# Who makes the low parts of the first expert's weights: a split between GpSimd and VectorE, or VectorE alone

## The chip, the core and the metric

The kernel runs on one core of a Trainium2 chip. A core has TensorE (matmuls, called PE in the profile), VectorE (DVE), ScalarE (ACT), GpSimd (POOL) and SyncE (SP), which here only issues DMAs; each runs its own list of instructions in order, and they wait for one another on semaphores. The metric is the device time of one execution in microseconds (us); lower is better.

## The reference, cut to what matters

One step of a model with 2048 prompt tokens and 64 sample tokens, 1024 wide: a mixer layer, a layer norm, and then a mixture of 16 gated-MLP experts of which each token uses two, and a second layer norm. The change lies at the start of the experts:

```
u2   = x * (1 + sc2) + sh2
g    = argmax(u2 @ w_group + b_group)            # one of 4 groups
e    = top_k(u2 @ w_route + b_route within g, 2) # two of its 4 experts, softmax weights
h    = silu(u2 @ w_gate[e]) * (u2 @ w_up[e])     # 1024 -> 256
y    = sum over the two e of weight[e] * (h @ w_down[e])
x    = layer_norm(ALPHA * x + (1 + g2) * y)
```

## The kernel before, in words

**Products in three pieces.** Every float32 matmul of the large products is made of three fast ones. An operand is split into a high part (a rounded copy, made by ScalarE) and a low part (the operand minus its high part, a subtraction of two tensors in SBUF). `split_product` (L1697 to L1699) multiplies high by high, high by low and low by high. An expert's weights are 128 x 6144 numbers: four parts of 1024 columns for gate and up (`GU_PARTS`) and two for down (`DN_PARTS`). `w_hi` counts the high parts that are ready and `w_lo` the low parts; TensorE waits for `w_lo` before it multiplies by them, and SyncE waits for it before it loads the next expert over the raw ones.

**Slots.** Tokens are sorted by expert into 48 slots of up to 128 rows. The sorting is done by VectorE with one-hot matrices and some matmuls, and ends with two increments of `idx_ready`: at the first (L1432) the token numbers of all slots are there, at the second (L1439) the slots' experts. Then, for each slot, GpSimd fetches the rows with an indirect DMA (`gather`, L651 to L655), TensorE transposes them (`turn_x`), ScalarE and VectorE take the high and low part out of PSUM (`x_evac`, L924 and L1513), TensorE multiplies by gate and up (`gate_up`), VectorE multiplies the two (`hidden`, L1524), TensorE transposes (`turn_h`), VectorE takes the low part (`hT_evac`, L1528), and TensorE multiplies by down. During the first slot of an expert the parts of the next expert are made (`split_next`, L919 on ScalarE, L1506 on VectorE); it reads the number of that expert from a register loaded from SBUF (`next_expert`, L1499).

**The first expert** is split apart from the others. ScalarE makes its six high parts in `first_hi` (L893): three as soon as the weights have landed and three after the exponentials of the routing. The low parts are shared out: GpSimd makes parts 0 and 1 early, while VectorE sorts; VectorE makes parts 2 and 3 behind `weights` (ten small instructions, L1450 to L1460, which work out the routing weights); GpSimd makes parts 4 and 5 (L639) behind the first two gathers. GpSimd counts its own on a semaphore `w0_lo`, and VectorE passes this on to `w_lo` with two tiny writes.

**VectorE's order before**, from the second `idx_ready` on: `weights`, parts 2 and 3, the wait for GpSimd's parts 0 and 1, three register loads, `x_evac(0)`, `hot_weights` (three products of 1632 elements, L1466 and L1468), `hidden(0)`, `x_evac(1)`, `hT_evac(0)`, the wait for GpSimd's parts 4 and 5, `slot_rows` and `slot_weights` (fourteen small instructions, L1472 to L1490), `split_next` for expert 1, `hidden(1)`, `x_evac(2)`. `slot_weights` raises `wgt_ok`, which ScalarE waits for before it makes the high parts of expert 1.

**TensorE's order** (unchanged): `turn_x(0)`, `gate_up(0)`, `turn_x(1)`, `turn_h(0)`, the matmuls that sort the routing weights (after `hotw_ready` of `hot_weights`), `gate_up(1)`, `turn_x(2)`, `down(0)`, `turn_h(1)`, `gate_up(2)` and so on. All orders are written out by hand.

Of the kernel before, what the change touches and what calls it, by code (L numbers as in the profile page):

```python
# [23 lines left out]
SPLIT = 1024  # L24
GU_PARTS, DN_PARTS = GU // SPLIT, DN // SPLIT
E_PARTS = GU_PARTS + DN_PARTS
# [2 lines left out]
PARTS = 2 * W_IN + 2 * KD * C  # L29
OUT_EARLY = 6  # L30
ROUTE = ((0, 4), (4, 8), (8, 12), (12, 17))
FIRST_DVE = (2, 4)
FIRST_HI = 3
ARENA = 21168
NR = NGR + NE
# [14 lines left out]
ALU = mybir.AluOpType  # L50
ACT = mybir.ActivationFunctionType
F32 = mybir.dt.float32
# [41 lines left out]
def build(nc, A):  # L94
    with ExitStack() as ctx:
        def sb(name, shape, dt=F32):
            return ctx.enter_context(nc.sbuf_tensor(name, shape, dt))
# [32 lines left out]
        def at(off, *shape):  # L130
            return place(arena, off, *shape)

        def part_at(off, *shape):
            return place(parts, off, *shape)
# [49 lines left out]
        w_hi, w_lo = part_at(0, 2, WE), part_at(2 * WE, 2, WE)  # L184
        xT_hi, xT_lo = part_at(4 * WE, KD, P), part_at(4 * WE + KD * P, KD, P)
        hT_hi, hT_lo = (part_at(4 * WE + 2 * KD * P + n * F, F // P, P) for n in range(2))
        w_raw = [at(n * WE, WE) for n in range(2)]
# [81 lines left out]
        spare = sb("spare", [1, 2])  # L269
# [9 lines left out]
            prj_copied out_mm out_evac out_stored out_s_stored w_out_in tiles_in tiles_s_in rt_in yTt0 yTt1 xres0  # L279
            xres1 mix_ready mix_used var_ready sd_ready z_norm u2_ready x1_ready x1_st0 x1_st1 u2_st0 u2_st1 u2T_mm  # L280
            u2T_ok rt_mm rt_ok m_ready rank_mm rank_used hot_part hot_one w_exp w_expd hot_ready idx_mm idx_ready w_raw0 w_raw1 xg0 xg1 xgT_mm
            w_hi w_lo w0_lo xT_hi_ok xT_lo_ok gu_mm sil_ok hid_ok hT_mm hT_hi_ok hT_lo_ok dn_mm y_act y_dve ys0 ys1
            fin_in fin_s_in dump_in g2_in wgt_ok hotw_ready wslot_mm dst_ok yr0 yr1 w_now_ok fvar_ready fsd_ready frs_ready fnorm
            fg_ok fb_ready fb_mm fo_act fo_pool fo_ok fo_stored""".split()}
        pair_in = sem("pair_in")
# [257 lines left out]
        def _(pool):  # L543
            o = Order(pool, S["pool_order"])
# [87 lines left out]
            x1_tile(NT - 2, 1, NT // 2 - 1)  # L632


            def first_lo(n):

                cols = slice(n * SPLIT, (n + 1) * SPLIT)
                pool.wait_ge(S["w_hi"], n + 1)
                pool.tensor_tensor(w_lo[:, 0, cols], w_raw[0][:, cols], w_hi[:, 0, cols].bitcast(F32),  # L639
                                   ALU.subtract).then_inc(S["w0_lo"], 1)  # L640

            for n in range(FIRST_DVE[0]):
                first_lo(n)
            pool.wait_ge(S["idx_ready"], 1)
            for b, n in ((0, NT // 2 + 1), (1, NT // 2)):
                pool.wait_ge(S[f"u2_st{b}"], 16 * n)
# [2 lines left out]
            def gather(s, b):  # L649

                o.did(pool.tensor_copy(tok_now[b][:], tok_i[:, ds(s, 1)]))  # L651
                o.wait()

                pool.tensor_tensor(spare[0:1, 1:2], ones[0:1, 0:1], ones[0:1, 0:1], ALU.mult)
                pool.indirect_dma_start(out=xg[b], out_offset=None, in_=u2_d,  # L655
                                        in_offset=bass.IndirectOffsetOnAxis(ap=tok_now[b][:, 0:1], axis=0)).then_inc(S[f"xg{b}"], 16)
# [15 lines left out]

            gather(0, 0)
            gather(1, 1)
            for n in range(FIRST_DVE[1], E_PARTS):
                first_lo(n)
            for n in range(2, 6):
                pool.wait_ge(S["xgT_mm"], 2 * n - 2)
                gather(n, n % 2)
# [337 lines left out]
        def _(dve):  # L1017
            o = Order(dve, S["dve_order"])
# [422 lines left out]
            def first_lo(n):  # L1441

                cols = slice(n * SPLIT, (n + 1) * SPLIT)
                dve.wait_ge(S["w_hi"], n + 1)
                o.did(dve.tensor_tensor(w_lo[:, 0, cols], w_raw[0][:, cols], w_hi[:, 0, cols].bitcast(F32), ALU.subtract))

            def weights():

                dve.wait_ge(S["w_expd"], 2)
                o.step(dve.tensor_reduce(g_sum, g_gap, axis=AX, op=ALU.add))  # L1450
                o.step(dve.tensor_scalar(w_sum, e_gap, ALPHA, ALPHA, ALU.mult, ALU.add))
                o.step(dve.tensor_tensor(g_sum, g_sum, w_sum, ALU.mult))
                o.step(dve.reciprocal(wgt[:, 0, :], g_sum))
                o.step(dve.tensor_tensor(wgt[:, 1, :], wgt[:, 0, :], e_gap, ALU.mult))
                w_flat, rest = wgt[:].rearrange("p k t -> p (k t)"), wgt_rest[:].rearrange("p k t -> p (k t)")
                o.step(dve.tensor_copy(wgt_b[:, 0, :], w_flat))
                o.step(dve.tensor_tensor(rest, w_flat, wgt_b[:, 0, :], ALU.subtract))
                o.step(dve.tensor_copy(wgt_b[:, 1, :], rest))
                o.step(dve.tensor_tensor(rest, rest, wgt_b[:, 1, :], ALU.subtract))
                o.step(dve.tensor_copy(wgt_b[:, 2, :], rest))  # L1460

            def hot_weights():

                by_piece = lambda v: by_tok(wgt_b[:, v, :].rearrange("p (k t) -> p k t", k=2), SLOTS)
                for v in range(2):
                    o.did(dve.tensor_tensor(hot_b[:, :, :, v, :], one_hot, by_piece(v), ALU.mult))  # L1466
                o.wait()
                dve.tensor_tensor(one_hot, one_hot, by_piece(2), ALU.mult).then_inc(S["hotw_ready"], 1)  # L1468

            def slot_rows():  # L1470

                o.step(dve.tensor_scalar(in_sample, tile_of, 16.0, None, ALU.is_ge))  # L1472
                o.did(dve.tensor_tensor(used, used, in_sample, ALU.subtract))
                o.did(dve.scalar_tensor_tensor(token, tile_of, float(P), r_sum, ALU.mult, ALU.add))
                o.step(dve.tensor_scalar(spread, iota_s[:], 0.0, part_i[:, 0:1], ALU.mult, ALU.add))
                o.step(dve.tensor_scalar(spread, spread, float(NTOK), None, ALU.add))
                o.step(dve.tensor_tensor(token, token, spread, ALU.subtract))
                o.step(dve.tensor_tensor(token, token, used, ALU.mult))
                o.did(dve.tensor_tensor(dst_i[:, 0, :], token, spread, ALU.add))
                o.step(dve.tensor_scalar(row, in_sample, -4096.0, 4096.0, ALU.mult, ALU.add))  # L1480
                o.step(dve.tensor_tensor(row, row, r_sum, ALU.add))
                dve.scalar_tensor_tensor(dst_i[:, 1, :], of_k, 2.0, row, ALU.mult, ALU.add).then_inc(S["dst_ok"], 1)
                dve.wait_ge(S["dst_ok"], 1)
# [13 lines left out]
            def next_expert(s):  # L1497

                return dve.value_load(slot_ei[0:1, 1, ds(s, 1)], min_val=0, max_val=NE - 1)  # L1499
# [9 lines left out]
            def x_evac(s):  # L1509
                for h in range(2):  # L1510
                    k = slice(4 * h, 4 * h + 4)
                    dve.wait_ge(S["xT_hi_ok"], 2 * s + h + 1)
                    dve.tensor_tensor(xT_lo[:, k, :], bank[h][:, :].rearrange("p (k n) -> p k n", n=P),  # L1513
                                      xT_hi[:, k, :].bitcast(F32), ALU.subtract).then_inc(S["xT_lo_ok"], 1)
# [11 lines left out]
            def hT_evac(s):  # L1526
                dve.wait_ge(S["hT_hi_ok"], s + 1)
                dve.tensor_tensor(hT_lo[:, :, :], bank[4][:, 0:F].rearrange("p (k n) -> p k n", n=P),  # L1528
                                  hT_hi[:, :, :].bitcast(F32), ALU.subtract).then_inc(S["hT_lo_ok"], 1)
# [12 lines left out]
                                             ALU.mult, ALU.mult).then_inc(S["y_dve"], 1)  # L1542


            weights()
            for n in range(*FIRST_DVE):
                first_lo(n)
            o.wait()
            dve.wait_ge(S["w0_lo"], FIRST_DVE[0])
            dve.memset(spare[0:1, 0:1], 0.0).then_inc(S["w_lo"], GU_PARTS)  # L1550
            dve.wait_ge(S["idx_ready"], 2)
            slots = [next_expert(s) for s in range(3)]
            x_evac(0)
            hot_weights()
            hidden(0, 0, first=True, weigh=False)
            x_evac(1)
            hT_evac(0)
            dve.wait_ge(S["w0_lo"], FIRST_DVE[0] + E_PARTS - FIRST_DVE[1])
            dve.memset(spare[0:1, 0:1], 0.0).then_inc(S["w_lo"], DN_PARTS)
            slot_rows()  # L1560
            slot_weights()
            slot_weight(0, 0)
# [9 lines left out]
            with dve.Fori(1, SLOTS // 2 - 1) as j:  # L1572
                for b in range(2):
                    s = 2 * j + 1 + b
                    slots = [next_expert(s - 1), next_expert(s)]
# [6 lines left out]
            s = SLOTS - 1  # L1582
# [439 lines left out]
```

## Time and profile before

| what | value |
|---|---|
| median of 3 runs | 1323.35 us (1321.33 to 1324.0) |
| the profiled execution, its own time | 1318.6 us |
| its span, first to last instruction | 1316.9 us |
| mean granted clock of TensorE over the span | 0.926 of full speed |
| busy share of the span, TensorE / VectorE / ScalarE / GpSimd | 88% / 71% / 41% / 40% |

Times in the trace are counted from the start of the span. The experts' stage begins at about 750 us and ends at about 1236 us. The profiled execution took 4.75 us less than the median of the timed runs, so differences are taken within the trace and set against the median.

### The profile page before, as it was taken

What the parts mean: (1) busy time and instruction counts of PE and PEld (TensorE: products, weight loads), DVE (VectorE), ACT (ScalarE), POOL (GpSimd) and SP (SyncE); (2) the same over time, 40 slices, a digit from 0 to 9 for tenths busy, and PEclk for the clock granted to TensorE, in tenths of its full rate; (3) what the DMA queues carried; (4) which work ended last, traced back from release to release, by engine and by line L of the source; (5) the groups of instructions that cost most, each with busy time, mean ns of one, the idle gap of its engine ahead of it and who ended that gap; (6) DMA issues with size and microseconds to landing.
All of it is one profiled execution on the core that took longest, in us unless ns stands there. A gap on an engine that the chain in (4) does not pass through costs nothing. (4 is left out here: it accounts for less than half of the span.)

```text
span 1316.9 us, 23159 instructions
## 1 busy us (share of the span) xinstructions
PE 1165.1 (88%) x6515; PEld 947.7 (72%) x6516; DVE 931.1 (71%) x1936; ACT 543.6 (41%) x923; POOL 526.0 (40%) x539
## 2 busy tenths in 40 slices
PE   4789999999998988999996289999999999999457
PEld 0269988998897867888885267787877777788311
DVE  2665988988898796678988976557675666543284
ACT  0354445435444532222221334456555554433253
POOL 1402122202211217665561425455564464444276
PEclk9779999999998989999997589999999999999755
DMA  9704033113302463453444558878998887564475
GB/s 322 282 1 152 18 126 127 64 64 127 127 14 98 139 227 129 144 176 133 140 151 150 185 178 225 226 223 206 268 268 242 228 217 206 136 127 90 98 293 207
DMA packets 106195, 215.15 MB, mean 163 GB/s; under 512 B 18091, under 2 KB 67759, under 8 KB 103187
## 3 DMA queue, kind: packets, MB, share of 16 engines
q1 hardware_dynamic: 85004, 163.14, 35.8%
q0 software_dynamic: 20736, 50.89, 17.3%
q10 hardware_dynamic: 415, 0.63, 0.2%
q8 instruction: 21, 0.34, 0.1%
q14 instruction: 19, 0.16, 0.0%
HBM read 153.93 MB, written 85.96 MB: 182 GB/s over the span
## 5 line engine op out<-in xcount | busy, mean ns | idle before, releaser
L1697 PE MATMUL bank<-parts 128*128 128x256 f32 (+2 forms) x1616 | 568.4, 352 | 35.0 <-DVE parts L1513 19.4
L1699 PE MATMUL bank<-parts 128*128 128x256 f32 (+2 forms) x1616 | 551.9, 342 | 0.0
L1698 PE MATMUL bank<-parts 128*128 128x256 f32 (+2 forms) x1616 | 551.4, 341 | 0.0
L1697 PEld LDWEIGHTS bank<-parts 128*128 128x128 f32 x1616 | 308.2, 191 | 83.1 <-issue 39.6
L1699 PEld LDWEIGHTS bank<-parts 128*128 128x128 f32 x1616 | 307.6, 190 | 35.3
L1698 PEld LDWEIGHTS bank<-parts 128*128 128x128 f32 x1616 | 308.4, 191 | 31.3
L586 POOL TENSOR_TENSOR arena<-arena 128x256 f32<-128x256 f32 (+1 forms) x36 | 26.9, 750 | 302.7 <-DVE h_last L1190 210.2
L1648 PE MATMUL bank<-ident,arena 128*128 128x128 f32 (+3 forms) x792 | 120.1, 285 | 21.5 <-DMA arena<-u_d,tok_now 6.4
L1648 PEld LDWEIGHTS bank<-ident,arena 128*128 128x128 f32 (+3 forms) x792 | 96.1, 148 | 52.2 <-issue 9.9
L944 ACT ACTIVATE arena<-bank,w_now 128x512 f32<-128x512 f32 x96 | 66.2, 689 | 126.2 <-PE bank L1699 73.5
L1506 DVE TENSOR_TENSOR parts<-arena,parts x90 | 104.8, 1220 | 13.4 <-ACT parts L919 13.4
L1541 DVE SCALAR_TENSOR_TENSOR arena<-bank,w_now,arena 128x512 f32<-128x512 f32 x96 | 69.2, 749 | 49.7 <-PE bank L1699 49.7
L919 ACT ACTIVATE parts<-arena x90 | 88.7, 1058 | 4.4 <-DVE slot_w L1490 4.4
L668 POOL DMA_INDIRECT z_d<-arena,dst_now x48 | 82.7, 1723 | 18.0 <-issue 18.0
L752 ACT ACTIVATE arena<-bank,proj_b 128x256 f32<-128x256 f32 x64 | 30.4, 476 | 142.5 <-PE bank L1699 140.1
L618 POOL TENSOR_TENSOR arena<-arena 128x1024 f32<-128x1024 f32 x16 | 52.6, 3285 | 49.5 <-ACT arena L854 49.5
L1513 DVE TENSOR_TENSOR parts<-bank,parts 128x512 fp32r<-128x512 f32 x96 | 61.8, 685 | 9.4 <-ACT parts L924 7.3
L929 ACT ACTIVATE arena<-bank 128x256 f32<-128x256 f32 x48 | 18.5, 386 | 113.8 <-PE bank L1699 112.6
L1124 DVE RECIPROCAL arena<-arena 128x256 f32<-128x256 f32 (+1 forms) x36 | 58.3, 1620 | 1.2
L670 POOL DMA_INDIRECT ysamp_d<-arena,dst_now x48 | 53.3, 1110 | 14.6 <-issue 14.6
L662 POOL COPY dst_now<-dst_i 128x2 int32 (+1 forms) x48 | 8.7, 181 | 125.3 <-ACT arena L944 125.2
L655 POOL DMA_INDIRECT arena<-u_d,tok_now x48 | 53.9, 1123 | 9.1 <-issue 9.1
(286 smaller groups left out, 1580.1 us busy)
## 6 DMA issues: line engine op xcount, KB each, us to landing
arena<-in_w_gate SPq DMA_DIRECT2D x16, 1024.0 KB, 5.8
arena<-in_w_up SPq DMA_DIRECT2D x16, 1024.0 KB, 11.0
arena<-in_w_down SPq DMA_DIRECT2D x16, 1024.0 KB, 13.4
arena<-in_w_ada SPq DMA_DIRECT2D x14, 1024.0 KB, 5.7
ada_arena<-in_w_ada SPq DMA_DIRECT2D x8, 1024.0 KB, 17.8
arena<-in_x_prompt SPq DMA_DIRECT2D x8, 1024.0 KB, 7.0
yT_d<-arena SPq DMA_DIRECT2D x16, 512.0 KB, 5.1
arena<-yT_d SPq DMA_DIRECT2D x16, 512.0 KB, 4.9
```

What stands on the lines that cost most here:

```text
L655: pool.indirect_dma_start(out=xg[b], out_offset=None, in_=u2_d, in_offset=bass.IndirectOffsetOnAxis(ap=tok_now[b][:, 0:1], axis=0)).then_i ...
L668: pool.indirect_dma_start(out=z_d, out_offset=bass.IndirectOffsetOnAxis(ap=dst_now[b][:, 0:1], axis=0), in_=y_sb[b], in_offset=None, compu ...
L919: act.activation(part(w_hi, e & 1, n), raw_part(e & 1, n), ACT.Copy).then_inc(S["w_hi"], 1)
L944: act.activation(y_raw[b][:, 512 * h:512 * h + 512], bank[5 + h][:, :], ACT.Copy, scale=w_now[b][:, 0:1]).then_inc(S["y_act"], 1)
L1124: o.step(dve.reciprocal(q_t[:, 0:n], q_t[:, 0:n]))
L1506: dve.tensor_tensor(part(w_lo, e & 1, n), raw_part(e & 1, n), part(w_hi, e & 1, n).bitcast(F32), ALU.subtract).then_inc(S["w_lo"], 1)
L1513: dve.tensor_tensor(xT_lo[:, k, :], bank[h][:, :].rearrange("p (k n) -> p k n", n=P), xT_hi[:, k, :].bitcast(F32), ALU.subtract).then_inc( ...
L1541: dve.scalar_tensor_tensor(y_sb[b][:, cols], bank[5 + h][:, :], w_now[b][:, 0:1], g2_row[:, cols], ALU.mult, ALU.mult).then_inc(S["y_dve"], 1)
L1648: return pe.transpose(out, in_, ident[0:rows, 0:rows])
L1697: pe.matmul(out, x_hi, w_hi, start=start, stop=False)
L1698: pe.matmul(out, x_hi, w_lo, start=False, stop=False)
L1699: return pe.matmul(out, x_lo, w_hi, start=False, stop=stop)
```

## The change

VectorE makes all six low parts of the first expert, and GpSimd makes none. Parts 0 to 3 come directly behind the second `idx_ready`, ahead of `x_evac(0)`; `weights` comes behind `x_evac(0)`; parts 4 and 5 come behind `hT_evac(0)`; the three register loads come last, behind them and ahead of `slot_rows`. Each subtraction counts on `w_lo` itself, so the semaphore `w0_lo` and the two tiny writes go.

```diff
-FIRST_DVE = (2, 4)
 ...
 @block.gpsimd
-            def first_lo(n):
-
-                cols = slice(n * SPLIT, (n + 1) * SPLIT)
-                pool.wait_ge(S["w_hi"], n + 1)
-                pool.tensor_tensor(w_lo[:, 0, cols], w_raw[0][:, cols], w_hi[:, 0, cols].bitcast(F32),
-                                   ALU.subtract).then_inc(S["w0_lo"], 1)
-
-            for n in range(FIRST_DVE[0]):
-                first_lo(n)
             pool.wait_ge(S["idx_ready"], 1)
 ...
             gather(0, 0)
             gather(1, 1)
-            for n in range(FIRST_DVE[1], E_PARTS):
-                first_lo(n)
 ...
 @block.vector
                 dve.wait_ge(S["w_hi"], n + 1)
-                o.did(dve.tensor_tensor(w_lo[:, 0, cols], w_raw[0][:, cols], w_hi[:, 0, cols].bitcast(F32), ALU.subtract))
+                dve.tensor_tensor(w_lo[:, 0, cols], w_raw[0][:, cols], w_hi[:, 0, cols].bitcast(F32),
+                                  ALU.subtract).then_inc(S["w_lo"], 1)
 ...
+            for n in range(GU_PARTS):
+                first_lo(n)
+            dve.wait_ge(S["idx_ready"], 2)
+            x_evac(0)
             weights()
-            for n in range(*FIRST_DVE):
-                first_lo(n)
-            o.wait()
-            dve.wait_ge(S["w0_lo"], FIRST_DVE[0])
-            dve.memset(spare[0:1, 0:1], 0.0).then_inc(S["w_lo"], GU_PARTS)
-            dve.wait_ge(S["idx_ready"], 2)
-            slots = [next_expert(s) for s in range(3)]
-            x_evac(0)
             hot_weights()
             hidden(0, 0, first=True, weigh=False)
             x_evac(1)
             hT_evac(0)
-            dve.wait_ge(S["w0_lo"], FIRST_DVE[0] + E_PARTS - FIRST_DVE[1])
-            dve.memset(spare[0:1, 0:1], 0.0).then_inc(S["w_lo"], DN_PARTS)
+            for n in range(GU_PARTS, E_PARTS):
+                first_lo(n)
+            slots = [next_expert(s) for s in range(3)]
             slot_rows()
```

## Rows read from the trace of the kernel before

**Rows 1.** The page: each engine's busy time, share of the span, instructions.
```profile
PE 1165.1 (88%) x6515; PEld 947.7 (72%) x6516; DVE 931.1 (71%) x1936; ACT 543.6 (41%) x923; POOL 526.0 (40%) x539
```

**Rows 2.** Waits of PE, 780 to 1245 us: total us, times, longest.
```profile
PE bank L1697 <- DVE parts L1513: 12.1, 14, 1.1
```

**Rows 3.** Timeline of DVE, the sorting: start, us, instruction.
```profile
729.88 1.62 DVE L1393 TENSOR_TENSOR ada_arena<-ada_arena,iota 128x272 f32<-128x272 f32 x1
...
732.01 1.72 DVE L1395 TENSOR_SCALAR ada_arena<-ada_arena 128x16 f32<-128x16 f32 x1
733.77 0.42 DVE L1396 TENSOR_TENSOR ada_arena<-lt,ada_arena 128x256 f32<-128x256 f32 x1
...
747.98 0.23 DVE L1439 TENSOR_TENSOR slot_ei<-ada_arena 128x48 int32<-128x48 f32 x1
```

**Rows 4.** Timeline of POOL, 728 to 759 us.
```profile
728.82 4.89 POOL L639 TENSOR_TENSOR parts<-arena,parts 128x1024 fp32r<-128x1024 f32 x2 [26.54 <-ACT parts L893]
...
747.97 1.17 POOL L655 DMA_INDIRECT arena<-u_d,tok_now  x1 [0.19 <-issue]
...
750.80 4.66 POOL L639 TENSOR_TENSOR parts<-arena,parts 128x1024 fp32r<-128x1024 f32 x2
...
755.66 1.15 POOL L654 TENSOR_TENSOR spare<-ones 1x1 f32<-1x1 f32 x1
756.97 1.79 POOL L655 DMA_INDIRECT arena<-u_d,tok_now  x1 [0.16 <-issue]
```

**Rows 5.** Timeline of DVE, the first slots.
```profile
750.25 5.26 DVE L1460 CAST wgt_b<-wgt_rest 128x34 bf16<-128x34 f32 x1
755.54 2.36 DVE L1445 TENSOR_TENSOR parts<-arena,parts 128x1024 fp32r<-128x1024 f32 x2
...
760.18 1.29 DVE L1513 TENSOR_TENSOR parts<-bank,parts 128x512 fp32r<-128x512 f32 x2 [2.11 <-issue]
761.39 3.62 DVE L1466 TENSOR_TENSOR arena<-arena,wgt_b 128x1632 bf16<-128x1632 bf16 x2
...
769.41 0.42 DVE L1524 TENSOR_TENSOR arena<-arena,bank 128x256 f32<-128x256 f32 x1 [2.52 <-ACT arena L929]
...
771.26 0.42 DVE L1528 TENSOR_TENSOR parts<-bank,parts 128x256 fp32r<-128x256 f32 x1
...
776.65 4.63 DVE L1506 TENSOR_TENSOR parts<-arena,parts  x4 [1.79 <-ACT parts L919]
...
781.59 1.28 DVE L1513 TENSOR_TENSOR parts<-bank,parts 128x512 fp32r<-128x512 f32 x2
```

**Rows 6.** Timeline of DVE, a later slot with two register loads.
```profile
840.15 0.15 DVE L1495 COPY w_now<-slot_w 128x1 f32 x1 [1.04 <-issue]
```

**Rows 7.** Timeline of ACT: high parts of the first expert; of the first rows.
```profile
745.31 2.93 ACT L893 ACTIVATE parts<-arena 128x1024 fp32r<-128x1024 f32 x3
...
754.54 0.60 ACT L924 ACTIVATE parts<-bank 128x512 fp32r<-128x512 f32 x1 [0.26 <-PE bank L1648]
```

**Rows 8.** Timeline of PE: starts after idle time.
```profile
464.08 0.77 PE L1697 MATMUL bank<-parts 128*128 128x512 f32 x1 [6.12 <-DVE parts L1145]
...
752.57 1.94 PE L1648 MATMUL bank<-ident,arena 128*128 128x128 f32 x8 [6.42 <-DMA arena<-u_d,tok_now]
761.81 0.79 PE L1697 MATMUL bank<-parts 128*128 x1 [7.30 <-DVE parts L1513]
...
783.21 0.49 PE L1697 MATMUL bank<-parts 128*128 x1 [1.04 <-DVE parts L1513]
```

**Rows 9.** Windows, PE alone: stretch, length, busy, PEclk, DMA share, GB/s.
```profile
460.00:462.00 2.00, 0.00 (x0) 0.77 0.33 133
...
466.00:468.00 2.00, 2.00 (x7) 0.53 0.90 272
```

**Rows 10.** Windows, all engines: stretch, length, PE, PEld, DVE, ACT, POOL busy, PEclk, DMA share, GB/s.
```profile
764.50:766.00 1.50, 1.50 (x7) 1.24 (x6) 1.47 (x2) 0.00 (x0) 0.00 (x0) 0.88 0.05 11
```

**Rows 11.** Timeline of SP's queue: the load of expert 2.
```profile
771.92 0.39 SPq L463 DMA_DIRECT2D arena<-in_w_gate  x1
```

More of the change, by code:

```diff
@@ L281, in build @@
             u2T_ok rt_mm rt_ok m_ready rank_mm rank_used hot_part hot_one w_exp w_expd hot_ready idx_mm idx_ready w_raw0 w_raw1 xg0 xg1 xgT_mm
-            w_hi w_lo w0_lo xT_hi_ok xT_lo_ok gu_mm sil_ok hid_ok hT_mm hT_hi_ok hT_lo_ok dn_mm y_act y_dve ys0 ys1
+            w_hi w_lo xT_hi_ok xT_lo_ok gu_mm sil_ok hid_ok hT_mm hT_hi_ok hT_lo_ok dn_mm y_act y_dve ys0 ys1
             fin_in fin_s_in dump_in g2_in wgt_ok hotw_ready wslot_mm dst_ok yr0 yr1 w_now_ok fvar_ready fsd_ready frs_ready fnorm
```

## The prediction

> **What bounds the kernel now.** I read the page first: TensorE is busy 88% of the span [rows 1]. Then its waits in the experts' stage: from 780 us to the end of that stage its largest wait, for `x_evac`, sums to 12.1 us in 14 pieces of at most 1.1 us [rows 2]. So from the third slot on TensorE hardly waits, its work is not touched by the change, and whatever moves the start of `gate_up(2)` moves the end by as much. The question is therefore only: by how much does `gate_up(2)` (783.21 us) [rows 8] move? The timelines of the engines from 728 to 784 us answer it. VectorE works there almost without a break, and three things stand out: two tiny instructions in the sorting and one tiny cast that are far too long [rows 3, 5], and TensorE idle for 7.30 us before `gate_up(0)` [rows 8].
>
> **Step 1, GpSimd's parts 0 and 1 go: the sorting gets 2.7 us shorter.** GpSimd's pair runs from 728.82 to 733.71, so its two ends are near 731.3 and 733.7 [rows 4]. L1393 on VectorE ends at 731.50 after 1.62 us and L1395 at 733.73 after 1.72 us, each right behind one of these ends, while L1396, which starts when the pair is over, takes 0.42 us for 256 elements [rows 3]. I read this as VectorE held up by GpSimd's subtractions. Alone, L1393 with 272 elements should take about 0.44 (an estimate from L1396) and L1395 with 16 at most the 0.23 of L1439 with 48 [rows 3]: 1.18 + 1.49 = 2.7 us saved. VectorE and what answers to it set this stretch, so both `idx_ready`, ScalarE's last three high parts and the first gather move forward by 2.7. The second `idx_ready` is then at 748.21 - 2.7 = 745.5 [rows 3].
>
> **Step 2, the front of the chain to `gate_up(0)`: 5.7 us more.** Before, VectorE's ten-instruction `weights` ends in a cast of 34 columns that lasts 5.26 us, until 755.51, as long as GpSimd's parts 4 and 5 (750.80 to 755.46) [rows 4, 5]. Then come 2.36 us for two subtractions and 2.11 us of idle time, the three register loads, and `x_evac(0)` ends at 761.47 [rows 5], though ScalarE's high part was there at 755.14 [rows 7]. After: four subtractions at 2.36 / 2 = 1.18 us [rows 5], 745.5 + 4.7 = 750.2. The high parts that they need end by 748.24 - 2.7 = 745.5 [rows 7], so nothing is waited for. The transposes start at 752.57 - 2.7 = 749.9 [rows 8], ScalarE's second high part ends at 755.14 - 2.7 = 752.4, and the second half of `x_evac(0)`, 1.29 / 2, ends at 753.1 [rows 5, 7]. VectorE is free by then: the four are hidden behind the gather and the transposes. Without that cover they would cost their 4.7. `gate_up(0)` started 0.34 behind `x_evac(0)` [rows 5, 8], so it starts at 753.4, 8.4 earlier.
>
> **Step 3, what now stands behind `x_evac(0)`.** `weights` without the stall: from 748.21 to 750.25 for nine instructions [rows 3, 5], with the tenth some 2.25 us. `hot_weights`: two products in 3.62, a third alike, 5.45 [rows 5]. VectorE is through at 753.1 + 2.25 + 5.45 = 760.8. `hidden(0)` needs `gate_up(0)`; before it came 7.60 us behind its start (769.41) [rows 5, 8], so it comes at 761.0. The cover holds, with 0.2 us to spare: a longer `weights` or `hot_weights` would count in full, a faster `gate_up(0)` would gain nothing. `hT_evac(0)` ends at 771.68 - 8.4 = 763.3 [rows 5].
>
> **Step 4, what VectorE takes over: 3.9 us given back.** Behind `hT_evac(0)` come parts 4 and 5, 2.36, and the three register loads. Their price lies between 1.04 us, the idle time left by two loads behind a subtraction that still runs [rows 6], and the 2.11 of the three before [rows 5]. I take three halves of 1.04, 1.56, since here too a subtraction runs ahead of them. Queued behind on VectorE are `slot_rows` and `slot_weights`; `wgt_ok` waits for these, ScalarE's high parts of expert 1 for `wgt_ok`, VectorE's low parts (four in 4.63 from 776.65) for those, and then come `hidden(1)` and `x_evac(2)` (781.59) [rows 5], on which `gate_up(2)` waits [rows 8]. None of this has slack: before, `gate_up(2)` was waiting for `x_evac(2)`. So `gate_up(2)` moves by -8.4 + 2.36 + 1.56 = -4.5 us, to 778.7; by the bounds of the loads -5.0 to -3.9. TensorE's own work ahead of it is 8.4 earlier, so this is where the gain goes: the stall moves from ahead of `gate_up(0)` to ahead of `gate_up(2)`.
>
> **Step 5, the clock: 1.5 us given back.** TensorE's idle time before `gate_up(2)` grows from 1.04 [rows 8] by 8.4 - 4.5 = 3.9 to about 4.9 us, with two transposes in it. After work that ended at 464.08 - 6.12 = 457.96 [rows 8], 0.77 granted in the 2 us from 460 means that the clock went from 2.4 to 1.2 GHz 3.1 us later, and 0.53 from 466 to 468 that it rose at 467.9, 3.8 us after the restart [rows 9]. In the stretch of the change 0.88 from 764.5 to 766 puts the rise at 764.9, 3.05 us after `gate_up(0)` began [rows 8, 10]. Half the work of a low stretch is lost. I take 3.05 / 2 = 1.5, with bounds 0 (it doesn't fall) and 3.8 / 2 = 1.9. What the Trainium skill ("TensorE: Matmul & The Clock Gate", Part 1) says, that the slow clock is the resting state and activity lifts it, speaks against the new idle time; by that rule the sum is that of the forecast, -3.0, and without it -4.5. The trace agrees with it at 461.1 us.
>
> **At nothing.** The two tiny writes and `w0_lo` sat in the stretch that step 2 replaces. SyncE's load of expert 2 (771.92) [rows 11] starts when `w_lo` is 6, now behind parts 4 and 5, at 763.3 + 2.4 = 765.7: earlier, and nobody waits for it. GpSimd's other gathers get no later than TensorE needs them.
>
> **The gather beside the subtractions.** The first gather's DMA instruction starts at 747.97, beside L1439 at 747.98 [rows 3, 4], and directly behind L1439 the four subtractions begin. Beside the pair of before, GpSimd's one-element write at 755.66 took 1.15 us, until the first subtraction was over and not the second, and the DMA instruction at 756.97 took 1.79, against 1.17, and outlived the second (757.90) by 0.86 [rows 4, 5]. So GpSimd waits for one subtraction and gets in between two. I take 0, since it asks while the tiny L1439 runs; the bounds are one subtraction, 1.1 us, and all four, 4.7. "GPSIMD Engine Reference" of the Trainium skill (8. Key points) says that GpSimd shares its way into SBUF with VectorE's instructions that have two SBUF inputs; by that the four subtractions speak against the change, and the sum would be between -3.0 and the third rival's +1.7. The trace agrees, with the 1.79.
>
> **Sum.** -2.7 - 5.7 + 2.36 + 1.56 + 1.5 = -3.0 us. The profiled execution, 1318.6 us, would take 1315.6. It lies 4.75 under the median of 1323.35; the same 3.0 off the median gives 1320.3, 0.23% less. A measurement can tell about 0.2%, 2.65 us, so the forecast lies just beyond that line.
>
> **Rivals.**
> First, *the clock holds*, or falls so late that `gate_up(2)` runs fast: -4.5, with cheap loads -5.0: 1318.8 to 1318.3. For it: the fall above came 3.1 us after the work and the new gap is cut in two by the transposes. Against: 4.9 us in all is more than 3.1. Chance 0.16.
> Second, *faster, but too little to tell*: the loads cost 2.11 and the clock 1.9 (-2.0, 1321.3), or the gather loses one subtraction (-1.9, 1321.4), or both (-0.8, 1322.5). 0.30. Beside it, *the sorting gets no shorter*, if L1393 and L1395 were slow for another reason: -0.3, 1323.0. The ends in step 1 speak against it. 0.06.
> Third, *slower: the gather starves*. If GpSimd got the port only behind all four, the first rows would come 4.7 later: -3.0 + 4.7 = +1.7, 1325.0, and with loads of 2.11 and a clock of 1.9 +2.7, 1326.0. It decides from 3.0 us on, that is when GpSimd is passed over by three subtractions. For it: they now run without a break. Against: the write at 755.66, let in after one. 0.12, of which 0.08 beyond 0.2%.
> The forecast itself has 0.36. Faster by over 0.2%: 0.36 + 0.16 = 0.52. Within: 0.30 + 0.06 + 0.04 = 0.40. Slower: 0.08.
>
> **Range.** 1317.8 to 1324.0: from half a microsecond under the first rival's bound over the second to just short of the starved gather.
>
> **What would show it.** Right: L1393 and L1395 at some 0.4 and 0.2 us; the cast L1460 at 0.2; `gate_up(0)` near 753.4 and hardly any idle time between `x_evac(0)` and `hidden(0)` on VectorE; TensorE idle some 4.9 us ahead of `gate_up(2)`, at half the clock as it starts, near 778.7. Wrong: a first L655 of 2 us and more (the third rival), L1393 still at 1.6, a granted clock of 1.00 throughout `gate_up(2)` (the first), or a new wait for GpSimd or a DMA later.

## The result, and the profile after

The changed kernel took 1312.98 us (median of 6 runs, 1310.66 to 1320.23) against 1322.12 (6 runs, 1319.02 to 1324.0): a ratio of 0.9942 (95% interval 0.9916 to 0.9969), by which it is some 7.7 us faster; the two medians lie 9.1 us apart. The forecast was 3.0 us less, with a range down to 5.5 us less. Its sign was right and its size too small. Two further timings of the same kernel gave 0.9965 (0.9946 to 0.9984) and 0.9934 (0.9908 to 0.9960).

The profiled execution after has a span of 1310.9 us, against 1316.9. TensorE's work is the same (page of the profile after, as in [rows 1]):

```profile
PE 1166.2 (89%) x6515; PEld 948.9 (72%) x6516; DVE 928.0 (71%) x1938; ACT 543.2 (41%) x923; POOL 515.8 (39%) x535
```

The timeline of VectorE after, in the sorting and the first slots (start, us, instruction):

```profile
729.70 0.44 DVE L1381 TENSOR_TENSOR ada_arena<-ada_arena,iota 128x272 f32<-128x272 f32 x1
...
730.65 0.17 DVE L1383 TENSOR_SCALAR ada_arena<-ada_arena 128x16 f32<-128x16 f32 x1
...
744.82 0.23 DVE L1427 TENSOR_TENSOR slot_ei<-ada_arena 128x48 int32<-128x48 f32 x1
744.97 4.62 DVE L1433 TENSOR_TENSOR parts<-arena,parts 128x1024 fp32r<-128x1024 f32 x4
751.09 1.48 DVE L1502 TENSOR_TENSOR parts<-bank,parts 128x512 fp32r<-128x512 f32 x2 [1.50 <-ACT parts L912]
...
754.55 0.18 DVE L1449 CAST wgt_b<-wgt_rest 128x34 bf16<-128x34 f32 x1
...
758.43 1.86 DVE L1457 TENSOR_TENSOR arena<-arena,wgt_b 128x1632 bf16<-128x1632 bf16 x1
761.97 0.42 DVE L1513 TENSOR_TENSOR arena<-arena,bank 128x256 f32<-128x256 f32 x1 [1.68 <-ACT arena L917]
...
764.15 2.35 DVE L1433 TENSOR_TENSOR parts<-arena,parts 128x1024 fp32r<-128x1024 f32 x2
766.42 0.18 DVE L1461 TENSOR_SCALAR ada_arena<-ada_arena 128x48 f32<-128x48 f32 x1
```

The long instructions of [rows 3, 5] are gone: 0.44 and 0.17 us in the sorting, and 0.18 for the cast that took 5.26. The four subtractions lie ahead of an idle 1.50 us, so they are hidden. Parts 4 and 5 end at 766.50, and `slot_rows` starts at 766.42, though three register loads stand between them. GpSimd's timeline after, as in [rows 4]:

```profile
744.81 1.17 POOL L645 DMA_INDIRECT arena<-u_d,tok_now  x1 [0.19 <-issue]
...
746.31 1.05 POOL L644 TENSOR_TENSOR spare<-ones 1x1 f32<-1x1 f32 x1
747.52 1.80 POOL L645 DMA_INDIRECT arena<-u_d,tok_now  x1 [0.16 <-issue]
```

The first gather is as quick as before, 1.17 us. The second loses some 1.7 us beside the subtractions, on its write and its DMA instruction; TensorE turns its rows only from 761.35 us on. TensorE's timeline after, its starts behind idle time, as in [rows 8]:

```profile
749.26 1.94 PE L1634 MATMUL bank<-ident,arena 128*128 128x128 f32 x8 [6.58 <-DMA arena<-u_d,tok_now]
752.90 0.79 PE L1683 MATMUL bank<-parts 128*128 x1 [1.70 <-DVE parts L1502]
...
776.53 0.44 PE L1634 MATMUL bank<-ident,arena 128*128 128x128 f32 x2 [2.37 <-DVE arena L1513]
778.00 0.49 PE L1683 MATMUL bank<-parts 128*128 x1 [1.04 <-DVE parts L1502]
```

`gate_up(0)` starts at 752.90 (forecast 753.4) and `gate_up(2)` at 778.00 (forecast 778.7). The idle time moved from ahead of the first to ahead of the second, as step 4 said; there it is now 2.37 + 1.04 = 3.41 us, not the 4.9 forecast. Waits of TensorE after, 775 to 1240 us (total, times, longest), as in [rows 2]:

```profile
PE bank L1683 <- DVE parts L1502: 11.7, 13, 1.1
```

Behind `gate_up(2)` no gain shows. From its transposes to the end of the span the three executions of before that were profiled in all have 528.1, 527.5 and 527.4 us, the three after 527.3, 528.1 and 528.9.

### The profile page after: what moved, and what is told of

It is laid out like the page before. It is cut to its first block and busy times, and to the rows that moved or that the text cites. A ratio compares the mean times of both kernels' runs of the same rounds, so it can differ in the third digit from the quotient of the medians.

```text
span 1310.9 us, 23155 instructions
## 1 busy us (share of the span) xinstructions
PE 1166.2 (89%) x6515; PEld 948.9 (72%) x6516; DVE 928.0 (71%) x1938; ACT 543.2 (41%) x923; POOL 515.8 (39%) x535
## 5 line engine op out<-in xcount | busy, mean ns | idle before, releaser
L617 POOL TENSOR_TENSOR arena<-arena 128x1024 f32<-128x1024 f32 x16 | 52.5, 3279 | 47.8 <-ACT arena L842 47.8
```

## The experiments

All are measured in one stretch, from VectorE's last copy of router logits (64 rows; L1284 before, L1272 after), which nothing here touches, to the transposes behind `gate_up(2)`. The first two columns of times count from that copy; "between" is from the first transpose behind `gate_up(0)` to the start of `gate_up(2)`. All times are from the timelines, in us.

| kernel | second idx_ready | gate_up(0) starts | it takes | between | gate_up(2) takes | stretch |
|---|---|---|---|---|---|---|
| before | 25.47 | 39.07 | 6.98 | 14.42 | 5.56 | 66.03 |
| before, again | 26.66 | 40.27 | 7.49 | 14.39 | 5.58 | 67.73 |
| before, third | 26.89 | 40.49 | 7.66 | 14.41 | 5.55 | 68.11 |
| after | 22.50 | 30.35 | 8.45 | 16.65 | 5.58 | 61.03 |
| after, again | 22.73 | 30.74 | 7.19 | 16.68 | 7.16 | 61.77 |
| after, third | 22.76 | 30.75 | 7.55 | 16.66 | 7.16 | 62.12 |
| GpSimd's parts 0 and 1 | 26.04 | 34.08 | 7.18 | 16.65 | 7.16 | 65.07 |
| parts 4 and 5 alone | 26.10 | 33.94 | 8.05 | 16.66 | 7.17 | 65.82 |
| loads first | 22.64 | 30.61 | 7.14 | 16.67 | 7.17 | 61.59 |
| parts 4 and 5 late | 22.49 | 30.37 | 7.14 | 15.16 | 5.56 | 58.23 |
| filled | 22.68 | 31.03 | 6.99 | 13.80 | 5.56 | 57.38 |
| kept busy | 22.72 | 29.97 | 5.58 | 17.44 | 5.58 | 58.57 |
| filled and busy | 22.74 | 31.09 | 5.59 | 14.90 | 5.58 | 57.16 |

**The changed kernel again.** No edit.

> The changed kernel once more, to settle the size. Theory 1 (the stage alone): the profile after puts gate_up(2) at 778.00 us against 783.21, and nothing behind it gains more than 0.8 us, so the rest of the 7.7 us that the ratio 0.9942 stands for is scatter between executions. It expects a ratio of 0.9955 to 0.9965, 5 to 6 us. Rival 2 (something behind gate_up(2) gains too in most executions, which the one profile of before doesn't show): the ratio is 0.994 again, 7 to 8 us.

1314.55 us (12 runs), ratio 0.9965, interval 0.9946 to 0.9984. The ratio is the upper end of what theory 1 expected, and the 4.6 us that it stands for lie just under its 5 to 6; rival 2's 0.994 is outside the interval. The profile adds what the first lacked: here `gate_up(2)` takes 7.16 us and not 5.58. Windows of this run, TensorE alone (stretch, length, busy, PEclk, DMA share, GB/s):

```profile
772.00:778.20 6.20, 3.89 (x22) 1.00 1.07 377
778.25:779.70 1.45, 0.43 (x2) 1.00 0.92 299
779.75:781.00 1.25, 1.25 (x3) 0.51 0.42 170
781.00:783.00 2.00, 2.00 (x6) 0.50 0.09 14
783.00:785.00 2.00, 2.00 (x10) 0.95 0.80 214
```

After the half-idle stretch the clock fell to 1.2 GHz as `gate_up(2)` began and rose 3.4 us later. That is step 5 of the prediction, with 1.6 us. In the first profile after, `gate_up(2)` began at 778.00 behind almost the same idle time, and the clock did not fall:

```profile
776.50:778.00 1.50, 0.44 (x2) 1.00 0.95 322
778.00:780.00 2.00, 2.00 (x9) 1.00 0.27 109
780.00:783.50 3.50, 3.50 (x17) 1.00 0.50 151
```

**GpSimd makes parts 0 and 1.**

```diff
@block.gpsimd
...
+            for n in range(2):
+                first_lo(n)
             pool.wait_ge(S["idx_ready"], 1)
...
@block.vector
...
-            for n in range(GU_PARTS):
+            for n in range(2, GU_PARTS):
                 first_lo(n)
```

On GpSimd, `first_lo` is that of before (its definition is left out here), but counts on `w_lo`.

> The changed kernel, but GpSimd makes parts 0 and 1 early, as before, and counts them on w_lo; VectorE makes 2 to 5. Theory 1 (step 1 of the prediction): GpSimd's pair holds VectorE up in the sorting, L1381 and L1383 go back from 0.44 and 0.17 to some 1.6 and 1.7 us, gate_up(2) starts 2.7 us later than in the changed kernel (about 780.7), and the time is 2.7 us, 0.2%, longer. Rival (the long instructions in the sorting had another cause): gate_up(2) at 778 as in the changed kernel, or earlier, since VectorE has two subtractions less.

1317.48 us, ratio to before 0.9989 (0.9967 to 1.0012), against 0.9965 of the changed kernel beside it. The sorting is 3.4 us longer than the mean of the three after (26.04 - 22.66), and so is the stretch (65.07 - 61.64). Theory 1 holds, with more than its 2.7 us, and not all in the place it named. What was L1381 is L1390 here and is at 1.61 again; what was L1383 is not long (0.17); but the last of the five 16-element additions ahead of them, L1327, takes 2.31 us. VectorE's lines of this run:

```profile
727.37 3.14 DVE L1327 TENSOR_TENSOR ada_arena<-ada_arena 128x16 f32<-128x16 f32 x5
...
731.53 1.61 DVE L1390 TENSOR_TENSOR ada_arena<-ada_arena,iota 128x272 f32<-128x272 f32 x1
```

**Only parts 4 and 5 move.**

```diff
+            weights()
-            for n in range(GU_PARTS):
+            for n in range(2, GU_PARTS):
                 first_lo(n)
             dve.wait_ge(S["idx_ready"], 2)
+            slots = [next_expert(s) for s in range(3)]
             x_evac(0)
-            weights()
...
-            slots = [next_expert(s) for s in range(3)]
```

with GpSimd's parts 0 and 1 as in the run above. As there, each subtraction counts on `w_lo` itself, so VectorE's waits for GpSimd's count and its tiny writes are gone too; what these are worth alone was not tested.

> The order before, with the one difference that VectorE makes parts 4 and 5 behind hT_evac(0) and no longer GpSimd behind the gathers; GpSimd keeps parts 0 and 1, weights and the register loads stay ahead of x_evac(0). Theory 1: the 5 us stall in the cast is the whole of what kept x_evac(0) waiting beyond the transposes, so the order is worth nothing: gate_up(0) at about 756.1 and gate_up(2) where the run with GpSimd's parts 0 and 1 has it, 780.7, within 0.5 us. Rival (the new order itself gains: weights and loads ahead of x_evac(0) are in the way): gate_up(2) 1.5 to 4 us later than in that run.

1318.34 us, ratio 0.9994 (0.9979 to 1.0009). `gate_up(0)` starts at 33.94 here and at 34.08 in the run above. `gate_up(2)` starts 0.74 us later (58.65 against 57.91), outside theory 1's 0.5 and far under the rival's 1.5; it comes from `gate_up(0)`, which takes 8.05 us against 7.18 because the low clock lasted longer in it. So the order of `weights` and the loads about `x_evac(0)` is worth nothing by itself; the stall in the cast is what kept `x_evac(0)` waiting, but for what the waits and writes cost. The cast in this run:

```profile
749.22 0.18 DVE L1458 CAST wgt_b<-wgt_rest 128x34 bf16<-128x34 f32 x1
```

In both this run and the kernel before, the cast starts 0.47 us after the second gather's DMA instruction on GpSimd (748.75 here, 749.77 before), which runs beside it for 1.00 us. Before, GpSimd's parts 4 and 5 came right behind that instruction, and the cast took 5.26; here nothing comes behind it. So the pair held the cast, not the gather. The profile has the pair begin 0.55 us after the cast; how it could hold a cast that had begun is not shown.

**The register loads first.**

```diff
             dve.wait_ge(S["idx_ready"], 2)
+            slots = [next_expert(s) for s in range(3)]
             x_evac(0)
...
-            slots = [next_expert(s) for s in range(3)]
             slot_rows()
```

> The changed kernel with one move: the three register loads directly ahead of x_evac(0) instead of behind parts 4 and 5. Step 4 of the prediction (a load costs 0.35 to 0.7 us on VectorE wherever it stands): last they cost 1.04 to 2.11, first at most 0.6, as VectorE idles 1.50 us there, so gate_up(2) starts 0.4 to 1.5 us earlier than 778.0. Rival (behind a running subtraction the loads cost nothing, as slot_rows at 766.42 against the subtraction's end at 766.50 suggests): gate_up(2) at 778.0 to 778.6, the same or later.

1314.39 us, ratio 0.9959 (0.9940 to 0.9977). "Between" is 16.67 without the loads in it and 16.66 with them, so the rival holds and step 4's price of the loads falls. The line of the loads in the first profile after, and in that of before (count, ns min/median/max, first and last start):

```profile
L1488 DVEq TENSOR_LOAD <-slot_ei x3: 299/306/554, 763.4 to 764.9; - x3
```

```profile
L1499 DVEq TENSOR_LOAD <-slot_ei x3: 298/306/553, 758.0 to 759.6; - x3
```

They take the same time in both. After, the first starts at 763.4, ahead of the two subtractions (764.15 to 766.50), and the last at 764.9: VectorE's sequencer does them while the subtractions run. Before, they stood behind a wait for the subtractions and a tiny write, and nothing ran beside them.

**The kernel before, again.** No edit.

> The kernel before, once more, for a second profile. From the copy of the counts (L1392) to the transposes behind gate_up(2) the first profile has 59.09 us, the changed kernel 54.09 and 54.83 in its two. Theory 1 (the stage alone, 4.3 to 5.0 us): 58 to 60 us again, with the cast at about 5 us. Rival (one of the profiles of before is an odd one): under 57 or over 61 us.

From the copy of the counts this profile has 56.61 us, under 57, which is the rival's side: the two profiles of before are not alike. The copy itself is late here, 11.12 us into the stretch of the table instead of 6.94, so it is no fixed mark where GpSimd makes parts 0 and 1. From the copy of the router logits, ahead of the pair, the stretch is 67.73 us against 66.03. The cast takes 5.26 us again. The sorting shows a different picture from [rows 3]. Its timeline of VectorE:

```profile
727.96 5.19 DVE L1330 TENSOR_TENSOR ada_arena<-ada_arena 128x16 f32<-128x16 f32 x5
...
734.17 0.44 DVE L1393 TENSOR_TENSOR ada_arena<-ada_arena,iota 128x272 f32<-128x272 f32 x1
...
735.12 0.17 DVE L1395 TENSOR_SCALAR ada_arena<-ada_arena 128x16 f32<-128x16 f32 x1
```

and of GpSimd:

```profile
728.43 4.69 POOL L639 TENSOR_TENSOR parts<-arena,parts 128x1024 fp32r<-128x1024 f32 x2 [26.03 <-ACT parts L893]
```

L1393 and L1395 are quick. Five additions of 16 elements take 5.19 us instead, until GpSimd's pair is over at 733.12: the last two take 2.27 and 2.26 us, each until one of GpSimd's two subtractions is over. After, where GpSimd has no pair, the same five (from 727.67) take 1.01:

```profile
727.67 1.01 DVE L1318 TENSOR_TENSOR ada_arena<-ada_arena 128x16 f32<-128x16 f32 x5
```

**Parts 4 and 5 late.**

```diff
             hT_evac(0)
+            slot_rows()
+            slot_weights()
             for n in range(GU_PARTS, E_PARTS):
                 first_lo(n)
             slots = [next_expert(s) for s in range(3)]
-            slot_rows()
-            slot_weights()
```

> The changed kernel with parts 4 and 5 and the register loads behind slot_rows and slot_weights instead of ahead of them. Theory (what ends at gate_up(2) is VectorE's own work, and wgt_ok starts ScalarE): wgt_ok comes 2.35 us earlier, the two subtractions fill the 1.78 us in which VectorE waited for ScalarE's first high part, and gate_up(2) starts 1.6 us earlier, 46.1 instead of 47.67 us behind the copy of the counts. Rival: down(0) now waits for parts 4 and 5, or ScalarE sets the pace of the high parts, and gate_up(2) comes no earlier (47.2 to 47.7).

1312.69 us, ratio 0.9928 (0.9902 to 0.9954). "Between" falls by 1.5 us to 15.16, where the theory expected 1.6, and `gate_up(2)` runs at the full clock, behind 1.89 us of idle time.

**Filled.** The same, with `slot_rows` ahead of `x_evac(0)`.

```diff
             dve.wait_ge(S["idx_ready"], 2)
+            slot_rows()
             x_evac(0)
...
             hT_evac(0)
-            slot_rows()
             slot_weights()
```

> The run before this one with slot_rows moved up as well, between the four subtractions and x_evac(0), where VectorE waited 1.50 us for ScalarE. Theory: gate_up(0) starts 0.8 us later, slot_rows takes its 2.3 us off the stretch behind hT_evac(0), so gate_up(2) starts 1.5 us earlier still, at 44.6 to 45.3 us behind the copy of the counts; TensorE then idles under 2 us ahead of it, its clock stays at 2.4 GHz, and the transposes behind gate_up(2) come at 50.3 to 51.2 against 54.83. Rival: the clock falls all the same (7.2 us for gate_up(2)), or gate_up(0) loses what is won: 52.5 and more.

1310.60 us, ratio 0.9921 (0.9901 to 0.9942). `gate_up(0)` starts 0.4 us later than the mean after, "between" is 13.80, and the stretch is 57.38, 4.3 us less than the mean after. `gate_up(2)` starts at 51.82 and the transposes at 57.38; counted from the copy of the counts, 6.93 us into the stretch, these are 44.89 and 50.45, inside the theory's 44.6 to 45.3 and 50.3 to 51.2.

**TensorE kept busy.** The added matmuls' results are not used. `keep_busy(n, out)` issues n matmuls on data of the sorting (its definition is left out).

```diff
+            keep_busy(11, bank[6][:, :])
             turn_x(0, 0, 1, first=True)
+            keep_busy(6, bank[6][:, :])
             gate_up(0, 0)
...
                 down(s - 1, first=s == 1)
+                if s == 1:
+                    for _ in range(10):
+                        pe.matmul(bank[2][:, 0:P], ident[:], tri[:], start=True, stop=True)
                 turn_h(s)
```

> The changed kernel with matmuls whose result nobody reads in TensorE's idle time: 11 ahead of the first transposes, 6 behind them, 10 ahead of turn_h(1). Theory (step 5 of the prediction: the idle time costs clock): gate_up(0) takes 5.5 us instead of 7.2 to 8.4 and gate_up(2) 5.6 instead of 7.2; hidden(0) is then held by hot_weights, so 0.7 us come from the first and 1.6 from the second, and the transposes behind gate_up(2) come at some 52.5 us behind the copy of the counts instead of 54.83. Rival: the clock falls and rises without regard to these, and they come at 54 to 55, or later where the idle matmuls are in the way.

1311.50 us, ratio 0.9928 (0.9905 to 0.9950). Windows of TensorE in this run, from ahead of the first transposes to the end of `gate_up(0)`:

```profile
743.00:747.20 4.20, 2.55 (x11) 1.00 0.41 125
747.20:750.00 2.80, 2.39 (x14) 1.00 0.62 186
750.20:753.00 2.80, 2.71 (x12) 1.00 0.52 190
753.00:755.80 2.80, 2.80 (x14) 1.00 0.02 6
```

The granted clock stays at 1.00, both `gate_up` take 5.58 us, and the stretch falls by 3.1 us; counted from the copy of the counts it ends at 51.6, earlier than the theory's 52.5. "Between" grows by 0.8, since `hidden(0)` now waits for `hot_weights`, as expected.

**The changed kernel and the one before a third time.** No edit.

> The changed kernel a third time, beside a third profile of the kernel before, since the two timings so far gave 0.9942 and 0.9965. Counted from VectorE's last copy of router logits (64 rows) to the transposes behind gate_up(2), the profiles so far give 66.03 and 67.73 us before and 61.03 and 61.77 us after. Theory 1 (the gain is all made in this stretch and is some 5.5 us, with a spread of 1 to 2 us that comes from where GpSimd's pair falls and from the clock): 61 to 62 us, and a ratio between 0.9942 and 0.9965, about 0.9955. Rival 2 (gains behind the stretch): under 0.9945.

> The kernel before, for a third profile. Theory 1: 66 to 68 us in the same stretch, with VectorE held up by GpSimd's pair for 2.5 to 4.2 us in the sorting, in some instructions between 728 and 734 us (which ones depends on when ScalarE's first high parts are done). Rival (the hold-up is an accident of some executions): under 1 us of it.

1313.28 us, ratio 0.9934 (0.9908 to 0.9960); the stretches are 62.12 after and 68.11 before, each 0.1 us above what was expected. In the third profile of before the same five additions are long again:

```profile
726.53 5.32 DVE L1330 TENSOR_TENSOR ada_arena<-ada_arena 128x16 f32<-128x16 f32 x5
```

That is a hold-up of 4.3 us, just above the 2.5 to 4.2 expected, so it is no accident of some executions. The stretch bears out theory 1. The ratio alone lies on the rival's side, with an interval that holds both, but the time behind the stretch, 528.9 against 527.4, has no gain in it.

**Filled and busy.** Both sets of edits, without the ten matmuls ahead of `turn_h(1)`.

> The filled order (slot_rows ahead of x_evac(0), parts 4 and 5 behind slot_weights) with the matmuls that nobody reads ahead of the first transposes and behind them. Theory: gate_up(0) takes 5.6 instead of 7.0 us, but hidden(0) is by then held by hot_weights, so no more than 0.5 us come of it: the transposes behind gate_up(2) at 56.9 to 57.4 us against 57.38, the ratio 0.992 as without them. Rival (TensorE's clock in gate_up(0) sets the path): 1.4 us earlier, 56.0.

1309.89 us, ratio 0.9922 (0.9896 to 0.9948). The stretch is 57.16 against 57.38: `gate_up(0)` gains 1.4 us and VectorE gives back 1.1 of it. The filled order is the version to keep: it needs no idle matmuls, and its stretch is 4.3 us shorter than the mean after and 9.9 us shorter than the mean before.

## Why the prediction was right in its course and wrong in its size

Means of the three profiles on either side:

| step of the sum | forecast | measured | how |
|---|---|---|---|
| 1, the sorting | -2.7 | -3.7 | idx_ready, 22.66 - 26.34 |
| 2, to the start of `gate_up(0)` | -5.7 | -5.65 | (30.61 - 39.94) + 3.68 |
| 4, parts 4 and 5 | +2.36 | +2.25 | between, 16.66 - 14.41 |
| 4, the register loads | +1.56 | 0 | inside the 2.25; loads first |
| 5, the clock | +1.5 | +1.4 | `gate_up(0)` +0.35, `gate_up(2)` +1.07 |
| sum | -3.0 | -5.65 | stretch, 61.64 - 67.29 |

**The step that failed is step 4's price of the loads**, 1.56 us taken between 1.04 and 2.11. Both bounds came from idle time in which the loads stood behind something that had ended or beside other work of the sequencer [rows 5, 6]. Behind two long subtractions they cost nothing, and zero was not among the bounds.

With step 1's 1.0 us this makes up the 2.7 us between forecast and stretch. A gain of 5.65 off the median of 1323.35 is 1317.7, just under the range by itself.

**Step 1 had the right cause and too small a size.** GpSimd's pair holds VectorE up, as undoing it showed. But how much depends on where in the sorting it falls, which changes from one execution to the next: 25.47, 26.66 and 26.89 us before, against 22.50 to 22.76 after. The profile that I read was the shortest of the three: for it alone the term is 2.8 us, close to the 2.7 forecast. I gave this term no bounds, so the range ended at 5.5 us less.

**Step 2 held, and step 3 in the main.** VectorE's work stayed hidden behind `gate_up(0)`, but with more to spare than 0.2 us: in the three profiles after, whose `gate_up(0)` took 8.45, 7.19 and 7.55 us, VectorE idled 1.68, 0.40 and 0.78 us ahead of `hidden(0)`. So a faster `gate_up(0)` did gain something; with one of 5.58 us `hot_weights` was the bound.

**Step 5 held on average and not in each execution.** In the first profile after, the first rival's case came true: `gate_up(2)` ran at 2.4 GHz. In the two others it lost 1.6 us. The row of the table also counts `gate_up(0)`, which step 5 did not speak of; for `gate_up(2)` alone the mean is 1.07. Of the six profiles with some 3.4 us of idle time ahead of `gate_up(2)`, five lost the 1.6 us, and what spared the sixth is not known. Keeping TensorE busy, or leaving it less idle time (1.89 us with parts 4 and 5 late), took the loss away in all four runs that did so. That agrees with what the Trainium skill ("TensorE: Matmul & The Clock Gate", Part 1) says, that activity is what lifts the slow clock.

**The third rival, the starved gather, did not happen**: 1.17 us for the first gather's DMA instruction. The second gather's was let in between two subtractions, as the prediction had read it from the kernel before.

**What stays open.** The stretch gives 5.65 us, 0.43%. The three timings give 0.58%, 0.35% and 0.66%, and each interval holds 0.43%. Their mean of 0.53% is not shown to be more than scatter: the 25 timed executions after have a mean 6.1 us under that of the 64 before, with an interval of 4.7 to 7.6 that holds 5.65. In the seven other kernels that were timed, too, the ratio lies within 0.06% of what the stretch alone gives. Before the stretch begins, the profiled executions of all kernels already differ by up to 4.8 us (720.3 to 725.1 us at the copy of the router logits), which no edit here touches.

## What to carry to other kernels

A helper on GpSimd is not free for VectorE: two subtractions of 128x1024, on which VectorE was not waiting, cost it 2.8 to 4.2 us in instructions of 16 to 272 elements, and two more stretched a cast of 34 columns by 5 us; so look in the timeline for tiny instructions that end when GpSimd's do. When a stall is removed from the start of an in-order list, add up what VectorE owes until the next place where TensorE waits; here 2.25 of 9.3 us came back there, and filling VectorE's idle time ahead of it was worth another 4 us, 1.1 of them from the clock in `gate_up(2)`. Take one profile's price of a contention as a sample, and give it bounds.

## What the runs showed of the hardware that was not expected

Register loads on VectorE ran beside its subtractions: three loads of 0.3 to 0.55 us between 763.4 and 765.2 us, with `slot_rows` starting 0.08 us before the last subtraction ended, while the same three left the engine idle for 2.11 us behind a wait [rows 5].

GpSimd's subtractions held up VectorE's additions of two SBUF tensors (five in 5.19 us instead of 1.01) and its cast (5.26 us instead of 0.18), while a reduction beside them (L1394 before, 0.44 us) ran through. VectorE's additions waited for one of GpSimd's subtractions at a time, 2.27 and 2.26 us, and GpSimd likewise for one of VectorE's (1.05 us instead of 0.18 for its write, 1.80 instead of 1.00 for its DMA instruction). Only the cast was not let in between two: it outlasted both of GpSimd's. That GpSimd and VectorE share their SBUF interfaces, and contend where VectorE's instruction has two SBUF inputs, is what "GPSIMD Engine Reference" of the Trainium skill (8. Key points) says. The trace agrees, with the 2.27 and 1.80 us.
